# A 31-tap depthwise convolution laid out as four tokens by 32 channels, with its projections in column groups of TensorE

## The chip, the cores and the metric
The kernel runs on the 8 cores of one Trainium2 chip. Each core takes one prompt sequence of 2048 tokens and 16 sample sequences of 8 tokens, so no core waits for another in the middle. The metric is the device time of the slowest core in microseconds. A core has TensorE (PE, with weight loads PEld), VectorE (DVE), ScalarE (ACT), GpSimd (POOL) and SyncE (SP), each with its own program order, and they meet through semaphores.

## What is computed
Two layers. Each projects x to a row of 2576 columns, which four mixers share; their outputs are concatenated and projected back, and a feed-forward follows. Mixer C, which the change touches most, and the gate of mixer B:

```python
z = x @ w_in
# B: low-rank forget gate (rank 16)
log_a = log_sigmoid(z_lr @ b_gate_w2 + b_gate_b) / GATE_TAU
# C: Conformer convolution module, 256 channels, 31 taps
c_a, c_g = split(z_c, 2)
c_full = concatenate([hist_c, c_a * sigmoid(c_g)], axis=1)
y_c = silu(layer_norm(causal_dwconv(c_full, c_conv_w) + c_conv_b, c_ln_g, c_ln_b))
new_c = c_full[:, -30:]
...
x = LN(ALPHA * x + concatenate([y_a, y_b, y_c, y_d]) @ w_out)
x = LN(ALPHA * x + square(relu(x @ w_ff1)) @ w_ff2)
```

## The kernel before
The tokens of a core are worked in 8 blocks: four blocks k of 512 prompt tokens per layer. The fourth of each layer (k = 3 and 7) also holds the 128 sample tokens as a second tile t = 1. A block has a list of mixer stages (`mixer_stages`), an output projection (`op`) and a feed-forward of 32 `up` and 32 or 40 `dn` stages of 8 matmuls each. A planner (`all_stages`, `weave`) writes one order of stages for all engines: the mixer stages of block k+2 are woven into the feed-forward of block k, in proportion to the PE times in the table `PE_US`. Each engine's program walks that one order and emits its own part of each stage; what it doesn't own in a stage it skips. So an engine's queue has its own share of neighbouring stages in this order, and waits inside one stage hold up what comes behind it on that engine. Weight tiles of 1 MB are loaded by SP, each placed some 16 us of planned PE time ahead of its use.

Layout: mixer activations are channel by token (channels in partitions). `project` (it calls the helper `mms`, L801, as do most matmuls) multiplies a weight slice of up to 128 columns with 512 tokens, 8 matmuls per stage. `lr` gives the 16 gate columns (16 of the 128 columns of the array in use); `cg` and `ca` give two halves j of 128 channels each. DVE multiplies the gate into `gCb`, with 30 columns of history ahead of it. `cconv` is then, for each half j, 31 matmuls of 512 tokens against diagonal weights `diagC` (one per tap), shifted by a column each. ACT takes the result out of PSUM with the bias (L1208) and squares it, DVE casts it (L1548), and `csum` sums both over channels by matmuls with ones. `cn` is the layer norm from these sums, on 128x512 tiles: mean and square (ACT L1217, L1218), variance (DVE L1554), logarithm and exponential (ACT L1220, L1222), subtraction and scaling (DVE L1560, L1565), and silu (ACT L1227) into `ymix`, which `op` reads.

PSUM banks: three for the mixer stages in turn (pool M), one for `go`, four for `up` and `dn`. A stage waits for the bank that it takes. POOL issues the casting transfers and computes the powers -0.5 of the norms (`cNH`, L1643, L1647, L1653). At the end of blocks 3 and 7 `cout` transposes the new conv state and SP writes it out: one transfer for the prompt, sixteen for the sample.

## Time and profile before

| | us |
|---|---|
| median of 3 runs | 1954.44 |
| lowest and highest of them | 1815.11 and 2057.3 |
| span of the profiled execution, slowest core (6) | 1805.5 |
| spans of the 8 cores | 1788.5 to 1805.5 |
| PE busy | 1635.3 (91%) |
| DVE busy | 853.4 (47%) |
| ACT busy | 712.2 (39%) |
| POOL busy | 150.4 (8%) |

The span is from the first to the last instruction of the core. A busy time is the union of an engine's instruction records; matmuls are pipelined, so one record of a matmul lasts longer than the distance to the next one. PEclk is the clock that TensorE was granted, as a share of 2.4 GHz; its lower level is 0.5, 1.2 GHz.

### The profile page before, as it was taken

The page shows a single profiled execution, that of the slowest core. Times are in us where ns is not written, and L with a number is a line of the kernel's source. Part 1 is how long each engine was busy: PE and PEld are TensorE (multiplying, and loading weights), DVE is VectorE, ACT ScalarE, POOL GpSimd, SP SyncE. Part 2 cuts the span into 40 slices and gives each one's busy share as a digit, 9 for nine tenths or more (in the row PEclk, how much of TensorE's full clock was granted, in tenths as well). Part 3 has the DMA queues.
Part 4 walks back from the last instruction along what each step waited for, and adds up shares of the span by engine and source line. Part 5 has one row for each costly group of instructions (what it writes and reads, how often), then busy time and mean ns, then how long its engine had stood idle before and what let it go on. Part 6 is the DMA issues. An engine that isn't in the chain of part 4 may idle for free.

```text
span 1805.5 us, 28185 instructions; the slowest of 8 cores (1788.5 to 1805.5 us)
## 1 busy us (share of the span) xinstructions
PE 1635.3 (91%) x9238; PEld 810.5 (45%) x9238; DVE 853.4 (47%) x1796; ACT 712.2 (39%) x1314; POOL 150.4 (8%) x172
## 2 busy tenths in 40 slices
PE   5777999998986899999999998999989899999996
PEld 2333444444442444444454453454445444444453
DVE  3534535543663245653555344553525663256325
ACT  3244344352431353534452263433533342436233
POOL 1201011110110010110101001000100100000000
PEclk9888999999998999999999999999999999999998
DMA  9999678877779349997898448422753345234332
GB/s 188 217 137 218 201 136 186 181 179 225 160 146 172 85 134 250 219 180 158 267 190 168 91 146 272 157 105 92 218 184 121 110 161 197 97 123 161 125 131 82
DMA packets 103564, 296.51 MB, mean 164 GB/s; under 512 B 16960, under 2 KB 67040, under 8 KB 79328
## 3 DMA queue, kind: packets, MB, share of 16 engines
q1 hardware_dynamic: 49056, 238.72, 39.7%
q0 software_dynamic: 53664, 55.64, 25.3%
q8 instruction: 79, 1.29, 0.3%
q14 instruction: 61, 0.50, 0.1%
q10 hardware_dynamic: 704, 0.35, 0.1%
HBM read 312.88 MB, written 68.62 MB: 211 GB/s over the span
## 4 chain that ended last, share of the span: by engine, by line
PE 70%; DMA 9%; DVE 9%; issue 7%; ACT 4%; POOL 0%; DVEq 0%; another core or an unknown queue 0%; ACTq 0%; SPq 0%; POOLq 0%
PE pst L801 44%; PE pst L1051 23%; DVE s_acc L1298 3%; DMA s_fr<-w_in 2%; DMA s_mr<-wc 2%; DMA x<-s_acc 2%; DMA s_fr<-wc 1%; DMA ngs<-scr 1%; ACT s_sring L1258 1%; PE pst L1032 1%; DMA yp<-s_acc 1%; ACT L1220 1%; ACT s_ymix L1227 1%; DVE s_hbuf L1586 1%; DVE s_acc L1301 0%
## 5 line engine op out<-in xcount | busy, mean ns | idle before, releaser
L1051 PE MATMUL pst<-s_fr,s_hbuf 128*128 128x512 bf16 x2176 | 509.5, 384 | 17.4 <-DMA s_fr<-wc 13.0
L801 PE MATMUL pst<-s_xbF,s_fr 128*128 128x512 bf16 (+1 forms) x2560 | 506.2, 350 | 6.0 <-ACT s_sring L1258 5.0
L801 PEld LDWEIGHTS pst<-s_xbF,s_fr 128*128 128x128 bf16 x2560 | 229.1, 98 | 242.7 <-issue 15.7
L1051 PEld LDWEIGHTS pst<-s_fr,s_hbuf 128*128 128x128 bf16 x2176 | 210.6, 99 | 262.0 <-issue 39.3
L1258 ACT ACTIVATE s_sring<-pst 128x512 f32<-128x512 f32 x320 | 168.7, 531 | 395.8 <-PE pst L801 325.7
L801 PE MATMUL pst<-s_xbM,s_mr 128*128 128x512 bf16 (+3 forms) x1280 | 255.1, 349 | 26.5 <-ACT scr L1194 13.4
L1593 DVE SCALAR_TENSOR_TENSOR s_acc<-s_acc,pst 128x512 f32<-128x512 f32 x204 | 139.1, 685 | 204.3 <-PE pst L1051 204.1
L801 PEld LDWEIGHTS pst<-s_xbM,s_mr 128*128 128x128 bf16 (+1 forms) x1280 | 114.1, 98 | 152.3 <-issue 39.2
L1586 DVE TENSOR_TENSOR s_hbuf<-s_sring 128x512 bf16<-128x512 f32 x120 | 73.3, 611 | 151.6 <-ACT s_sring L1258 151.6
L801 PE MATMUL pst<-s_mr,s_ymix 128*128 128x512 bf16 x544 | 128.2, 384 | 5.9 <-ACT s_ymix L1227 5.9
L1261 ACT ACTIVATE s_hbuf<-s_sring 128x512 bf16<-128x512 f32 x200 | 113.1, 566 | 18.6 <-ACT s_sring L1258 0.4
L801 PE MATMUL pst<-scr,s_diagC 128*128 128x512 bf16 (+1 forms) x620 | 118.5, 349 | 0.0
L1653 POOL TENSOR_TENSOR s_fst<-s_fst,s_cNH 128x1 f32<-128x1 f32 x68 | 54.7, 804 | 723.4 <-DVE s_fst L1291 723.4
L1073 ACT ACTIVATE s_junk<-s_acc 128x512 bf16<-128x512 f32 x136 | 85.2, 626 | 59.6 <-DVE s_acc L1571 36.7
L1571 DVE SCALAR_TENSOR_TENSOR s_acc<-s_acc,pst 128x512 f32<-128x512 f32 x68 | 46.6, 686 | 99.8 <-PE pst L801 48.0
L1301 DVE SCALAR_TENSOR_TENSOR s_acc<-s_acc,s_fst,s_lng 128x1024 f32<-128x1024 f32 x68 | 87.3, 1284 | 13.1 <-DVE s_acc L1298 12.6
L1298 DVE SCALAR_TENSOR_TENSOR s_acc<-s_acc,s_fst,s_lng 128x1024 f32<-128x1024 f32 x68 | 87.3, 1284 | 1.5 <-DVE s_fst L1291 0.3
L801 PEld LDWEIGHTS pst<-s_mr,s_ymix 128*128 128x128 bf16 x544 | 53.4, 99 | 70.4 <-issue 9.4
L801 PEld LDWEIGHTS pst<-scr,s_diagC 128*128 128x128 bf16 x620 | 56.6, 97 | 59.8
L1595 DVE SCALAR_TENSOR_TENSOR s_acc<-s_acc,pst 128x512 f32<-128x512 f32 x68 | 46.7, 686 | 73.3 <-PE pst L1051 73.1
L801 PE MATMUL pst<-s_mr,s_xbM 128*128 128x256 bf16 x512 | 65.1, 283 | 9.3 <-DMA s_mr<-wc 8.7
L1548 DVE CAST scr<-scr 128x512 bf16<-128x512 f32 (+1 forms) x20 | 7.7, 387 | 127.5 <-ACT scr L1208 127.5
(164 smaller groups left out, 1233.2 us busy)
## 6 DMA issues: line engine op xcount, KB each, us to landing
s_fr<-wc SPq DMA_DIRECT2D x118, 1024.0 KB, 6.9
s_mr<-wc SPq DMA_DIRECT2D x42, 1024.0 KB, 10.8
wc<-w_ff POOLq DMA_DIRECT2D x22, 1024.0 KB, 35.6
wc<-s_fr SPq DMA_DIRECT2D x13, 1024.0 KB, 10.1
s_fr<-w_ff POOLq DMA_DIRECT2D x10, 1024.0 KB, 11.7
x<-s_acc SPq DMA_DIRECT2D x17, 512.0 KB, 4.8
s_acc<-x SPq DMA_DIRECT2D x17, 512.0 KB, 6.9
s_acc<-xp SPq DMA_DIRECT2D x16, 512.0 KB, 11.1
```

Source lines behind the costliest of these rows:

```text
L801: ins = pe.e.matmul(out, lhsT, rhs, start=start and i == 0, stop=stop and i == len(pieces) - 1, **kw)
L1051: ins = pe.e.matmul(b.c(0, 512), hidden(k, q, hc, c * 128, 128), w.c(hc * 512, 512), start=hc == 0, stop=hc == 7)
L1073: act.e.activation(junk.c(0, 512), a.c(0, 512), AF.Square, accum_out=stat(k, w, c).c(2 + ch, 1)).then_inc(*up("sq", k, w, c, ch))
L1258: act.e.activation(r.c(0, tn), bank("up", k, q, hc, t).c(0, tn), AF.Relu).then_inc(*free("up", k, q, hc, t))
L1261: act.e.activation(hidden(k, q, hc, t0, tn), r.c(0, tn), AF.Square).then_inc(*up("hid_a", k, q, hc, t))
L1298: dve.e.scalar_tensor_tensor(x.c(0, 1024), x.c(0, 1024), f.c(12, 1), g.c(0, 1024), ALU.subtract, ALU.mult).then_inc(*up("nb", k, w, c))
L1301: dve.e.scalar_tensor_tensor(x.c(0, 1024), x.c(0, 1024), f.c(14, 1), g.c(1024, 1024), ALU.mult, ALU.add).then_inc(*up("nx", k, w, c))
L1571: dve.e.scalar_tensor_tensor(x.c(0, 512), x.c(0, 512), ALPHA, bank("op", k, c, ch).c(0, 512), ALU.mult, ALU.add, accum_out=stat(k, 0, c).c ...
L1586: dve.e.tensor_tensor(hidden(k, q, hc, t0, tn), x, x, ALU.mult).then_inc(*up("hid_v", k, q, hc, t))
L1593: ins = dve.e.scalar_tensor_tensor(x.c(0, 512), x.c(0, 512), 1.0 if q else ALPHA, bank("dn", k, q, ch, c).c(0, 512), ALU.mult, ALU.add)
L1595: ins = dve.e.scalar_tensor_tensor(x.c(0, 512), x.c(0, 512), 1.0, bank("dn", k, q, ch, c).c(0, 512), ALU.mult, ALU.add, accum_out=stat(k, ...
L1653: pool.e.tensor_tensor(f.c(14, 1), f.c(13, 1), cNH.c(0, 1), ALU.pow).then_inc(*up("nr", k, w, c))
```

## The change
Tokens are grouped in fours: partition 32 r + c of a new buffer `Q` holds channel c of a group of 32 channels at token 4 u + r, u = 0..127 (a "quad" u). Eight groups g of 32 channels make the 256.

- `cg` and `ca` write this layout directly (`project_quads`): for each g and each of the 8 row blocks of the weights four matmuls of 32 weight columns, one per r, with every fourth token as the moving operand, each into its own 32 partitions of PSUM. That is 128 matmuls of 32x128 per stage instead of 8 of 128x512.
- `cconv`: the taps that connect one quad with the quads before it make a 128x128 weight `wq` per quad distance d; nine matmuls per group, with `Q` as the stationary operand, so that the result is token by channel (quad in partitions).
- the norm is now per token on rows of 256 channels: DVE adds the bias out of PSUM, bn_stats and bn_aggr per r, POOL the power -0.5, ACT the scaling; a new stage `ct` transposes back on PE, and ACT's silu with the gain writes `ymix`. `csum` is gone.
- `lr` puts its 8 matmuls into four column groups, whose sum the gate matmul (now 128 rows, `gw2` four times) forms.
- the weights `wq` are built by DVE in four stages `wq` of the first block of a layer. The history is 8 columns of quads. The conv state goes out in 32 small transfers per block 3 and 7, and the state is loaded by POOL instead of SP.
- the planner's table gets the new stages' times, so the weave changes too.

The core of the diff, in the order PE (up to `ct`), DVE, POOL, ACT, SP:

```diff
-         "cconv": 6.7, "csum": 0.87, "dv": 1.75, "du": 1.73, "sp": 0.45, "op": 1.73, "tr": 0.45, "up": 1.73, "dn": 1.73,
+         "cconv": 1.95, "ct": 0.45, "dv": 1.75, "du": 1.73, "sp": 0.45, "op": 1.73, "tr": 0.45, "up": 1.73, "dn": 1.73,
...
     for t in range(len(toks(k))):
-        out += [("cconv", k, t, 0), ("cconv", k, t, 1), ("csum", k, t), ("cn", k, t)]
+        out += [("cconv", k, t, 0), ("cconv", k, t, 1), ("cn", k, t), ("ct", k, t)]
...
+            def project_quads(stage, k, tile, c0, j):
...
+                    for g in range(4):
+                        for kc in range(8):
+                            for r in range(4):
+                                ins = pe.e.matmul(b.c(g * u, u, parts=32, p0=32 * r), w.c(kc * n + c0 + 32 * g, 32),
+                                                  xbM.ap(kc * NTX + t0 + r, [[4, u]] if t == 0 else [[4, 2], [8, 16]]), start=kc == 0, stop=kc == 7)
...
                 elif stage == "lr":
-                    project("lr", k, ("m", k, 0), 512, 16)
...
+                        for kc in range(8):
+                            ins = pe.e.matmul(b.c(0, tn, parts=32, p0=32 * (kc % 4)), w.c(kc * n + 512, 32), xbM.c(kc * NTX + t0, tn),
+                                              start=kc < 4, stop=kc >= 4)
...
                 elif stage == "cconv":
-                    mms(tview(b, 0, tn, kind), [(diagC.c((j * 31 + i) * 128, 128), cview(s.gCb, j, s.LC, 30, tn, kind, i)) for i in range(31)]
-                        ).then_inc(*full("cconv", k, t, j))
+                    for i in range(4):
+                        g = 4 * j + i
+                        for d in [1, 2, 3, 4, 5, 6, 7, 8, 0]:
+                            x = s.Q.c(g * QH + d, u) if t == 0 else s.Qs.c(g * QS + 16 * d, 32)
+                            o, n = ((d - 1) * 128, 128) if d else (1024, 64)
+                            ins = pe.e.matmul(b.c(i * 128, n, parts=u), x, wq.c(g * WQ + o, n), start=d == 1, stop=d == 0, skip_group_check=True)
...
+                elif stage == "ct":
+                    b = take(pe, "ct", k, t)
+                    pe.wait_ge(*at("cz", k, t))
+                    for j in range(2):
+                        for r in range(4):
+                            ins = pe.e.transpose(b.c((4 * j + r) * u, u), s.zt.c(r * 256 + j * 128, 128, parts=u), identb.c(0, u, parts=u))
...
                 elif stage == "cconv":
+                    dve.wait_ge(*got("cconv", k, t, j))
+                    dve.e.tensor_tensor(s.cvt.ap(j * 128, [[32, 4], [256, 4], [1, 32]], parts=u),
+                                        bank("cconv", k, t, j).ap(0, [[128, 4], [32, 4], [1, 32]], parts=u),
+                                        cbias.ap(j * 128, [[32, 4], [0, 4], [1, 32]], parts=u), ALU.add).then_inc(*free("cconv", k, t, j))
                 elif stage == "cn":
+                    for r in range(4):
+                        dve.e.bn_stats(s.bst.c(r * 6, 6, parts=u), s.cvt.c(r * 256, 256, parts=u)).then_inc(*up("cnorm", k, t, "b", r))
+                    for r in range(4):
+                        dve.wait_ge(*at("cnorm", k, t, "b", r))
+                        dve.e.bn_aggr(s.cmv.c(r * 2, 2, parts=u), s.bst.c(r * 6, 6, parts=u)).then_inc(*up("cnorm", k, t, "m", r))
+                    dve.wait_ge(*at("cnorm", k, t, "m", 3))
+                    dve.e.tensor_scalar(s.crs.c(0, 4, parts=u), s.cmv.ap(1, [[2, 4]], parts=u), 1.0, EPS, ALU.mult, ALU.add).then_inc(*up("cnorm", k, t, "v"))
+                    dve.wait_ge(*at("crs", k, t))
+                    dve.e.scalar_tensor_tensor(s.cnm.c(0, 4, parts=u), s.cmv.ap(0, [[2, 4]], parts=u), -1.0, s.crs.c(4, 4, parts=u), ALU.mult, ALU.mult
+                                               ).then_inc(*up("cnorm", k, t, "n"))
...
+                    pool.wait_ge(*at("cnorm", k, t, "v"))
+                    pool.e.tensor_tensor(s.crs.c(4, 4, parts=u), s.crs.c(0, 4, parts=u), cNH.c(0, 4, parts=u), ALU.pow).then_inc(*up("crs", k, t))
...
+                    for r in range(4):
+                        ins = act.e.activation(s.zt.c(r * 256, 256, parts=u), s.cvt.c(r * 256, 256, parts=u), AF.Identity,
+                                               bias=s.cnm.c(r, 1, parts=u), scale=s.crs.c(4 + r, 1, parts=u))
+                    ins.then_inc(*up("cz", k, t))
...
                 elif stage == "cout":
-                            for q in range(16):
-                                sp.e.dma_start(out=DAP(ncs_d, l * 480 * 256 + q * 30 * 256 + 22 * 256, [[256, 8], [1, 256]]),
+                            for j in range(2):
+                                for g in range(4):
+                                    for q in range(2):
+                                        sp.e.dma_start(out=DAP(ncs_d, l * 480 * 256 + (22 + 4 * q) * 256 + (4 * j + g) * 32,
+                                                               [[30 * 256, 16], [256, 4], [1, 32]]),
```

PE's program around the convolution of block 1, before: L801 on `s_diagC` is `cconv`, L801 on `s_onesb` is `csum`, L1051 are `dn` stages of block 0, 8 matmuls each.

```order
L801 MATMUL pst<-scr,s_diagC 128x512 x31
L1051 MATMUL pst<-s_fr,s_hbuf 128x512 x24
L801 MATMUL pst<-scr,s_diagC 128x512 x31
L1051 MATMUL pst<-s_fr,s_hbuf 128x512 x16
L801 MATMUL pst<-scr,s_onesb 128x512 x4
L1051 MATMUL pst<-s_fr,s_hbuf 128x512 x8
L801 MATMUL pst<-s_xbF,s_fr 128x512 x16
```

The same place after the change: L845 is the last `ca` stage, L1039 is `cconv`, L1108 are `dn` stages, L1048 is `ct`.

```order
L845 MATMUL pst<-s_xbM,s_mr 32x128 x128
L1108 MATMUL pst<-s_fr,s_hbuf 128x512 x8
L1039 MATMUL pst<-s_wq,scr 128x128 x8
L1039 MATMUL pst<-s_wq,scr 128x64
...
L1108 MATMUL pst<-s_fr,s_hbuf 128x512 x8
L1048 MATMUL pst<-s_cmask,scr 128x128 x8
L1108 MATMUL pst<-s_fr,s_hbuf 128x512 x8
```

The two halves of the convolution now stand together, and `ct`, which waits for the norm, has one `dn` stage ahead of it; before, `csum` had two, and waited for a cast and a square only. (In blocks 2, 4 and 5 it is also one, in block 3 one for each tile, in block 6 two, in block 7 two `up` stages for the first tile and two `dn` for the second.)

DVE's program at the norm of block 1, after: L1624 is the bias out of PSUM, L1669 the eviction of a `dn` stage, L1633 to L1640 the norm.

```order
L1624 TENSOR_TENSOR scr<-pst,s_cbias 128x4x4x32 x2
L1669 SCALAR_TENSOR_TENSOR s_acc<-s_acc,pst 128x512
L1633 BN_STATS scr<-scr 128x6 x4
L1636 BN_AGGR scr<-scr 128x2 x4
L1638 TENSOR_SCALAR scr<-scr 128x4
L1640 SCALAR_TENSOR_TENSOR scr<-scr 128x4
L1669 SCALAR_TENSOR_TENSOR s_acc<-s_acc,pst 128x512
```

The eviction of the `dn` stage that covers `ct` stands ahead of bn_stats in blocks 1 and 3; in blocks 2, 4 and 5 the norm's DVE operations come before it.

## Rows read from the trace of the kernel before

**Rows 1.** The page: the span, and busy time of each engine.
```profile
span 1805.5 us, 28185 instructions; the slowest of 8 cores (1788.5 to 1805.5 us)
PE 1635.3 (91%) x9238; PEld 810.5 (45%) x9238; DVE 853.4 (47%) x1796; ACT 712.2 (39%) x1314; POOL 150.4 (8%) x172
```

**Rows 2.** The page: the chain that ended last, share of the span by engine.
```profile
PE 70%; DMA 9%; DVE 9%; issue 7%; ACT 4%; POOL 0%; DVEq 0%; another core or an unknown queue 0%; ACTq 0%; SPq 0%; POOLq 0%
```

**Rows 3.** Timeline of PE, block 1: start us, us, then what ran, count.
```profile
227.72 5.34 PE L1051 MATMUL pst<-s_fr,s_hbuf 128*128 128x512 bf16 x24
232.90 6.87 PE L801 MATMUL pst<-scr,s_diagC 128*128 128x512 bf16 x31
239.60 3.62 PE L1051 MATMUL pst<-s_fr,s_hbuf 128*128 128x512 bf16 x16
```

**Rows 4.** Groups of PE by form: count, busy us and mean ns, idle before.
```profile
L801 PE MATMUL pst<-scr,s_diagC 128*128 128x512 bf16 x496 | 109.7, 379 | 0.0
L801 PE MATMUL pst<-scr,s_onesb 128*128 128x512 bf16 x32 | 8.2, 379 | 1.0 <-DVE scr L1548 1.0
L801 PE MATMUL pst<-s_xbM,s_mr 128*16 128x512 bf16 x64 | 18.6, 443 | 9.4 <-DMA s_mr<-wc 6.3 <-DMA s_mr<-w_in 3.2
L801 PE MATMUL pst<-s_xbM,s_mr 128*128 128x512 bf16 x944 | 221.2, 379 | 3.3 <-ACT scr L1119 2.5 <-DMA s_mr<-wc 0.4 <-DVE scr L1405 0.2
```

**Rows 5.** Timeline of PE: transposes of 128 columns, and four matmuls of 64.
```profile
103.95 0.61 PE L841 MATMUL pst<-s_cmask,s_row 128*128 128x128 bf16 x8
...
78.19 0.28 PE L930 MATMUL pst<-scr 128*128 128x64 bf16 x4
```

**Rows 6.** Timeline around L966 (four column groups), and its starts in 50 ns slices.
```profile
557.19 0.59 PE L801 MATMUL pst<-s_xbF,s_fr 128*128 128x512 bf16 x2
557.71 0.60 PE L966 MATMUL pst<-scr 128*32 128x64 bf16 x32
558.32 1.89 PE L801 MATMUL pst<-s_xbF,s_fr 128*128 128x512 bf16 x8
...
557.70:557.75 0.05, 0.04 (x4) 0.04 (x8) 1.00 2.25 184
557.75:557.80 0.05, 0.05 (x12) 0.05 (x16) 1.00 2.77 102
557.80:557.85 0.05, 0.05 (x16) 0.05 (x16) 1.00 0.24 41
```

**Rows 7.** Timeline of PE: 16 matmuls in two column groups after a wait, and the next.
```profile
1434.15 0.64 PE L1012 MATMUL pst<-s_wsT,scr 128*64 128x128 bf16 x16 [0.52 <-DVE scr L1496]
1434.72 1.90 PE L1051 MATMUL pst<-s_fr,s_hbuf 128*128 128x512 bf16 x8
```

**Rows 8.** Timeline of PE: one half of the sample convolution, block 7.
```profile
1563.33 2.24 PE L801 MATMUL pst<-scr,s_diagC 128*128 128x128 bf16 x31
```

**Rows 9.** Groups of DVE, POOL and ACT by form.
```profile
L1405 DVE TENSOR_TENSOR scr<-pst,s_cmask 128x512 bf16<-128x512 f32 x34 | 23.3, 687 | 22.6 <-PE pst L912 22.6
L1476 DVE BATCH_NORM_STATS2 scr<-scr 128x6 f32<-128x256 f32 x34 | 12.9, 418 | 36.4 <-ACT scr L1181 36.4
L1479 DVE BATCH_NORM_AGGREGATE scr<-scr 128x2 f32<-128x6 f32 x34 | 5.9, 174 | 0.6
L1485 DVE TENSOR_SCALAR scr<-scr 128x4 f32<-128x4 f32 x6 | 1.3, 216 | 0.2 <-issue 0.2
...
L1647 POOL TENSOR_TENSOR scr<-scr,s_cNH 128x4 f32<-128x4 f32 x6 | 6.8, 1128 | 2.7 <-DVE scr L1485 2.4
...
L1154 ACT ACTIVATE scr<-s_Sbd 128x256 bf16<-128x256 f32 x8 | 3.3, 414 | 0.0
```

**Rows 10.** Waits of PE: for what, us in total, times, longest; the first from 120 us on.
```profile
PE pst L801 <- DVE scr L1548: 4.1, 2, 3.7
...
117.34 4.90 PE L801 MATMUL pst<-s_mr,s_ymix 128*128 128x512 bf16 x12 [5.86 <-ACT s_ymix L1227]
```

**Rows 11.** Timeline: two waits of PE; windows: PE, PEld, DVE, ACT, POOL busy, PEclk, DMA share, GB/s.
```profile
538.46 0.59 PE L941 MATMUL pst<-s_cmask,scr 128*128 128x128 bf16 x4 [4.73 <-DVE scr L1430]
635.56 0.45 PE L1000 MATMUL pst<-s_ident,scr 128*128 128x128 f32 x1 [4.59 <-ACT scr L1234]
...
539.00:546.00 7.00, 3.90 (x16) 1.90 (x16) 4.51 (x9) 0.00 (x0) 0.00 (x0) 0.57 1.05 246
636.00:641.00 5.00, 5.00 (x15) 1.73 (x13) 0.69 (x1) 0.28 (x1) 0.00 (x0) 0.54 0.10 24
```

**Rows 12.** Timeline of SP's queue at the end of block 3.
```profile
636.47 6.03 SPq L1745 DMA_DIRECT2D ncs<-scr  x16
643.58 0.35 SPq L1694 DMA_DIRECT2D s_fr<-wc  x1
```

More of the change, by code:

```diff
@@ L16 @@
 EPS = 1e-5
-NCV = 77
+NCV = 13
+U4 = 128
+QH = 8 + U4
+QS = 16 * 10
+WQ = 8 * 128 + 64
 NSB = 4
@@ L153, in us_of @@
         t *= 1.25
-    if stage[0] == "cconv" and stage[2] == 1:
-        t = 1.8
     return t
@@ L576, in __init__ @@
         self.rsd = r2.take(NCH * 2, F32)
+        self.wv = r2.take(8 * 34, F32) if k % NSB == 0 else None
 def DAP(t, off, dims):
@@ L794, in cview, with quads, normed @@
             return buf.ap(j * L + shift, [[1, n]]) if kind == "p" else buf.ap(j * L + H + 512 + shift, [[H + 8, 16], [1, 8]])
+        def quads(k, t):
+            return U4 if t == 0 else 32
+        def normed(k, t):
+            return read("ct", k, t)
         def tensor(pe):
@@ L814, in project @@
                         ).then_inc(*full(stage, k, *key, t))
+            def project_quads(stage, k, tile, c0, j):
+                n = wcols(tile)
+                w = wbuf(tile)
+                for t, (t0, tn, kind) in enumerate(toks(k)):
+                    u = quads(k, t)
+                    b = take(pe, stage, k, j, t)
+                    pe.wait_ge(*landed(tile))
+                    for c in range(t0 // 128, (t0 + tn) // 128):
+                        pe.wait_ge(*read("turn", k, c))
+                    for g in range(4):
[3 more added lines that the diff above has]
+                                                  xbM.ap(kc * NTX + t0 + r, [[4, u]] if t == 0 else [[4, 2], [8, 16]]), start=kc == 0, stop=kc == 7)
+                    ins.then_inc(*full(stage, k, j, t))
             def project_rows(stage, k, tile, c0, p):
@@ L843, in tensor @@
                 elif stage == "lr":
-                    project("lr", k, ("m", k, 0), 512, 16)
+                    tile = ("m", k, 0)
+                    n, w = wcols(tile), wbuf(tile)
+                    pe.wait_ge(*at("zero"))
+                    for t, (t0, tn, kind) in enumerate(toks(k)):
+                        b = take(pe, "lr", k, t)
+                        pe.wait_ge(*landed(tile))
+                        for c in range(t0 // 128, (t0 + tn) // 128):
+                            pe.wait_ge(*read("turn", k, c))
+                        for kc in range(8):
+                            ins = pe.e.matmul(b.c(0, tn, parts=32, p0=32 * (kc % 4)), w.c(kc * n + 512, 32), xbM.c(kc * NTX + t0, tn),
+                                              start=kc < 4, stop=kc >= 4)
+                        ins.then_inc(*full("lr", k, t))
                 elif stage == "gate":
-                    pe.wait_ge(*at("gw2", l))
+                    pe.wait_ge(*at("gw2", l, 3))
                     for t, (t0, tn, kind) in enumerate(toks(k)):
@@ L970, in tensor @@
                     pe.wait_ge(*at("stc", k))
-                    for grp in range(4):
-                        for j in range(2):
-                            b = take(pe, "cst", k, grp, j)
-                            pe.e.transpose(b.c(0, 120), s.stcst.ap(grp * 256 + j * 128, [[1, 128]], parts=120),
-                                           ident32.ap(0, [[1, 120]], parts=120)).then_inc(*full("cst", k, grp, j))
+                    for j in range(2):
+                        b = take(pe, "cst", k, j)
+                        for g in range(4):
+                            for grp in range(4):
+                                for r in range(4):
+                                    o = 0 if r >= 2 else 1
+                                    ins = pe.e.matmul(b.ap(g * 128 + grp * 32 + o, [[8, 4], [1, 8 - o]], parts=32, p0=32 * r),
+                                                      s.stcst.c(grp * 256 + j * 128 + g * 32, 32, parts=120),
+                                                      identb.ap(4 * o + r - 2, [[30, 4], [4, 8 - o]], parts=120), start=True, stop=True)
+                        ins.then_inc(*full("cst", k, j))
@@ L1674, in sync @@
                         sp.wait_ge(*got("gate", k - 1, 0))
-                    sp.e.dma_start(out=gw2.c(0, 128, parts=16), in_=DAP(gw2_d, l * 16 * 128, [[128, 16], [1, 128]])).then_inc(*up16("gw2", l))
+                    else:
+                        sp.wait_ge(*at("gz"))
+                    for j in range(4):
+                        sp.e.dma_start(out=gw2.c(0, 128, parts=16, p0=32 * j), in_=DAP(gw2_d, l * 16 * 128, [[128, 16], [1, 128]])
+                                       ).then_inc(*up16("gw2", l, j))
                 elif stage == "dl":
@@ L1812, in _cvec, with _cwv @@
     return out
+def _cwv(inp):
+    w = np.asarray(inp["c_conv_w"], np.float32)
+    out = np.zeros((2, 4, 32, 8, 34), np.float32)
+    for s in range(4):
+        for n in range(34):
+            d, r = (n // 4 + 1, n % 4) if n < 32 else (0, n - 32)
+            i = 4 * d - 2 - r + s
+            if 0 <= i < 31:
+                out[:, s, :, :, n] = w[:, i].reshape(2, 8, 32).transpose(0, 2, 1)
+    return np.ascontiguousarray(out.reshape(2, 128, 8 * 34))
 def _dbt(inp):
```

307 lines of the change are left out of this document (162 added, 145 removed).

## The prediction
> **What bounds the kernel now.** I read the page first, then the chain that ended last, then the timeline of TensorE around the convolution, then the waits. The page gives a span of 1805.5 us with PE busy 91% of it, DVE 47%, ACT 39% [rows 1]. The chain that ended last is 70% PE; DMA and DVE have 9% each [rows 2]. So PE time saved is time saved, as long as PE doesn't stand still for it somewhere else. The timeline of block 1 shows why the convolution matters: 31 matmuls of 128x512 in 6.87 us, twice per block, with feed-forward matmuls directly before and after and no idle [rows 3]. One matmul's record lasts 0.38 us, so (6.87 - 0.38) / 30 = 216 ns lie between two starts. That is the price of 512 columns at full clock.
>
> **What the change takes off PE, per block of 512 tokens.** 62 convolution matmuls, 4 column sums, 8 of lr and 32 of cg and ca, all of 512 columns [rows 4]: 106 x 216 ns = 22.9 us.
>
> **What it adds, per block.** Three prices are needed.
> - A full-array matmul of 128 columns: 8 transposes in 0.61 us, one record 0.22, so 56 ns apart; of 64 columns: (0.28 - 0.19) / 3 = 29 ns [rows 5].
> - Four matmuls in four column groups: of the 16 of 32x64 that begin at 557.71, 4 are under way in the first slice of 50 ns, 12 in the second and all 16 in the third [rows 6]: 8 start within one slice, four per 25 ns. Four side by side cost about what one matmul of 64 columns costs, and I take its 29 ns. It isn't a queue filled beforehand: after a wait for DVE, 16 matmuls in two column groups still came (0.64 - 0.22) / 15 = 28 ns apart, half of 56 [rows 7].
> - Going into and out of column groups: two matmuls of 512 columns from 557.19 are fed in by 557.62, and the first small one starts at 557.71; the last small one starts 0.19 before the end of the records at 558.31 and feeds 0.03, and the next large one starts at 558.32 [rows 6]: 0.09 going in and 0.17 coming out. I take 0.2 us per stage, as the place of rows 7 has 0.09 on the way out.
>
> cg and ca: 4 stages x 32 sets of four x 56 ns = 7.2 us (6.9 before). lr: two sets of four with 512 columns, 0.4. The convolution: 64 matmuls x 56 + 8 x 29 ns = 3.8 us (13.4 before). ct: 8 transposes, 0.45. Five stages in column groups: 1.0. Together 12.9 us, so a block saves 10.0 us and eight blocks 80 us. The two blocks with sample tokens add a set of four per small projection piece (128 x 29 - 32 x 56 ns = 1.9 us) and give back some of it in cst and the 128-column convolution (67 ns each before, [rows 8]): +2 us for both.
>
> The rule against this in the Trainium skill is in "TensorEngine Tiling (Array Packing)", Key Properties: changing the tiling mode drains the engine. The 0.2 us per stage is what the trace shows of it.
>
> **Where PE will stand still.** The column sums waited only for a cast; the new transposes, ct, wait for the whole norm, and ct stands close behind the convolution. In the order of block 1 there is one feed-forward stage of 8 matmuls (1.73 us) between them. The chain that ct waits for, from the end of the last convolution matmul, with the nearest rows [rows 9]: DVE adds the bias out of PSUM 0.69; four bn_stats 4 x 0.38 (12.9 / 34); four bn_aggr 4 x 0.17; a small tensor_scalar 0.21; POOL's pow 1.11 (128x4); a small DVE operation 0.2; four ACT activations of 128x256 4 x 0.41; six hand-overs of about 0.1. That is 6.8 us. PE is covered for 1.7, so it waits 5.1 us. In blocks 1 and 3 DVE also has the eviction of that feed-forward stage ahead of bn_stats in its queue, and cannot run it before the stage is done: 1.7 us more, 6.8 us of waiting. Blocks 6 and 7 have two stages as cover, with evictions ahead of the norm in the queue: about 5.1 again. Counting the second chains of the two sample blocks there are nine such waits: 2 x 6.8 + 7 x 5.1 = 49 us. Of the waits for the old column sums 4.1 us go away [rows 10]. Block 0 had its norm exposed before too: PE stood still 5.86 us ahead of the output projection [rows 10]; I take that as unchanged.
>
> What is queued behind the waiting ct on PE is the feed-forward stage and all behind it; DVE and ACT have nothing to evict then, so nothing else moves.
>
> The waits also cost clock. After the wait of 4.73 us at 538.46 the granted clock is 0.57 over the next 7 us, after that of 4.59 us it is 0.54 while PE was busy all 5 us [rows 11]; that is the level of 1.2 GHz instead of 2.4 for most of it, about 2.3 us lost. I take 2 us per wait: 18 us.
>
> **The rest.** DVE's building of the diagonals is replaced by as many operations of about the same length, later in the first block of a layer. ACT loses ten activations and a table load per block and gains six activations; it isn't the bound, so nothing. SP: the outputs of the conv state were one transfer and sixteen in 6.03 us of SP time, with a weight tile's load behind them [rows 12]; now there are 32, so the tile comes some 5.6 us later; with 16 us planned ahead of its use most is covered; +5 us for both sample blocks.
>
> **Sum.** -80 + 2 + 49 - 4 + 18 + 5 = -10 us. The profiled execution has 1805.5 us of span; the lowest run, 1815.11, lies 9.6 above it, and the median of the three runs shown, 1954.44, is 139 us higher for reasons that this profile doesn't show. Made against the profiled execution: 1815 - 10 = 1805 us. That of such a saving in PE work only an eighth arrives is the point of this forecast.
>
> **Rivals.**
> - *The chain ahead of ct is much shorter or covered.* For it: DVE and ACT are half idle, and small operations overlap. Against it: each step waits for the one before, and each duration is a row. With half of the wait and no loss of clock: -80 + 2 + 25 - 4 + 5 = -52, 1763 us.
> - *Reading every fourth token halves the rate.* The quads' moving operand steps by four elements; no matmul of this trace does that. Below: nothing, at 56 ns. Above: the nearest row is the sample convolution, in runs of 8 elements, 67 ns for 128 columns instead of 56 [rows 8], where the odd shifts must cost most; if each element took the time of two, 128 x 56 ns = 7.2 us more per block, 57 in all: 1862 us. I take 56, as most of the penalty in that row is for the runs, which quads don't have. The Trainium skill ("SBUF — State Buffer", Door 1: The DMA port swizzle) says that strides are free as long as two elements lie in one 16-byte line, which a step of four bf16 just meets; by it the sum stays as it is.
> - *The column groups don't overlap in long runs* (the one that ends well slower): 512 small matmuls per block one after another, 56 ns each, are 28.7 us instead of 7.2: +21.5 per block, +172, 1977 us. For it: the trace has at most 32 of them in a row and the quads have 128. It decides from about 26 ns per small matmul on (then +6 per block). Against it: rows 6 and 7. The Trainium skill ("TensorE: Matmul & The Clock Gate", Wait — 56ns, not 53.3ns?) speaks of about 62 ns per matmul with hardware decode off, which would end in this same place; the 29 ns per set of four speaks against it here.
>
> **How the numbers follow.** The forecast 0.55 (its own range 1785 to 1835: waits of 4 to 6 us, 0 to 3 us of clock each, +10 if the first two blocks' saving is lost to their DMA waits), the covered chain 0.21, the halved rate 0.14, no overlap 0.10. What this kernel's measurement can tell from no change is about 2%, 36 us. Faster by more: nearly all of the covered chain and a little of the forecast's lower tail, 0.23. Slower: no overlap, most of the halved rate, a little tail, 0.23. Within 2%: 0.54. The range for 8 in 10 runs from 1757 (the covered chain's middle) to 1866 (the halved rate).
>
> **What would show it.** In the profile after: 128 matmuls of 32x128 in about 1.9 us per stage (7.4 if they don't overlap, 3.7 at half rate); 72 convolution matmuls in 3.8 us; a wait of PE at the ct line ended by ACT, nine times, 5 to 7 us each and half clock behind them; PE's busy time down by 60 us or more while the span hardly moves. The prediction is wrong if the waits at ct sum to less than 25 us, or the stages of cg and ca take over 3 us.

## The result, and the profile after

The changed kernel is slower: its median is 1980.8 us beside 1884.8 us for the kernel before in the same comparison. Both medians hold executions in which four of the cores show a lower granted clock than the other four, whatever the kernel, so all ratios are formed without the executions in which this is plain. The ratio is then 1.0555 (95% interval 1.0507 to 1.0603). One per cent is 18 us (the kernel before takes 1814 us), so the change costs about 100 us where 10 were to be saved, and the time lies above the forecast's range.

The page of the kernel after: span, granted clock of the core shown, busy time of the engines, the chain that ended last, and the queue that carries instructions (packets, MB).

```profile
span 1908.8 us, 38256 instructions; the slowest of 8 cores (1883.9 to 1908.8 us)
...
core 4: 1908.8 us, clock 0.943
...
PE 1648.8 (86%) x14230; PEld 907.8 (48%) x14416; DVE 856.5 (45%) x1850; ACT 678.9 (36%) x1252; POOL 161.9 (8%) x184
...
PE 68%; DMA 9%; issue 9%; DVE 8%; ACT 2%; SPq 2%; POOL 1%; DVEq 0%; ACTq 0%; POOLq 0%
...
q8 instruction: 119, 1.95, 0.4%
```

Beside [rows 1] PE is not busy 60 us less, but 13.5 us more, and has some 5,000 more matmuls. Beside [rows 2] "issue" (time in which an engine waits for nothing that the profile shows) went from 7% to 9%, and SP's queue from nothing to 2%.

What PE waits for in the kernel after (us in total, times, longest):

```profile
PE pst L1048 <- ACT scr L1269: 52.7, 10, 6.5
PE pst L845 <- issue: 29.0, 14, 4.7
...
PE pst L1039 <- issue: 8.6, 2, 6.1
```

The first line is the wait at ct that the forecast priced at 49 us. The other two are new: PE stands still at the projections of cg and ca (L845) and at the convolution (L1039), and no semaphore is what it waits for.

The timeline of PE at the convolution of block 2, after:

```profile
374.87 3.94 PE L845 MATMUL pst<-s_xbM,s_mr 128*32 128x128 bf16 x128
378.97 1.67 PE L1108 MATMUL pst<-s_fr,s_hbuf 128*128 128x512 bf16 x7 [0.16 <-issue]
...
380.92 3.92 PE L845 MATMUL pst<-s_xbM,s_mr 128*32 128x128 bf16 x128
...
390.69 2.08 PE L1039 MATMUL pst<-s_wq,scr 128*128 128x128 bf16 x36
...
394.33 2.07 PE L1039 MATMUL pst<-s_wq,scr 128*128 128x128 bf16 x36
...
403.38 1.01 PE L1048 MATMUL pst<-s_cmask,scr 128*128 128x128 bf16 x8 [5.25 <-ACT scr L1269]
```

The convolution does what was forecast: 36 matmuls in 2.08 us where 31 took 6.87 [rows 3]. But a projection stage takes 3.94 us, not 1.9. One record is 0.295 us long here, and the stage is 32 sets of four side by side, so (3.94 - 0.295) / 31 = 118 ns lie between two sets, where 56 were forecast.

The same kernel in the first block (last column: idle before):

```profile
93.25 2.43 PE L845 MATMUL pst<-s_xbM,s_fr 128*32 128x128 bf16 x76 [1.10 <-issue]
...
100.19 2.71 PE L845 MATMUL pst<-s_xbM,s_fr 128*32 128x128 bf16 x85 [2.78 <-issue]
...
103.38 1.34 PE L845 MATMUL pst<-s_xbM,s_fr 128*32 128x128 bf16 x37
...
108.25 2.86 PE L845 MATMUL pst<-s_xbM,s_fr 128*32 128x128 bf16 x91 [3.53 <-issue]
```

A stage is 128 matmuls (52 + 76, 43 + 85, 37 + 91), and the standstills fall inside it, where the code has no wait. The clue is in the queue of instructions: 79 packets in the kernel before, 119 now. 1.95 MB / 119 is 16 KB each. The 40 packets more go with the 10,170 matmuls and weight loads of PE that the page has more (28,646 against 18,476), about 254 to a packet. Two of the experiments below confirm it: with 5,120 and 7,680 of these instructions fewer, their pages have 99 and 89 packets, 256 instructions to each.

So two theories stood beside the wait at ct: the step of four in the moving operand halves the rate, and PE asks for instructions faster than they are brought.

### The profile page after: what moved, and what is told of

It reads as the page before. It is cut to its first block, busy times and chain, and to the rows that moved or that the text cites. A ratio compares the mean times of both kernels' runs of the same rounds, so it can differ in the third digit from the quotient of the medians.

```text
span 1908.8 us, 38256 instructions; the slowest of 8 cores (1883.9 to 1908.8 us)
## 1 busy us (share of the span) xinstructions
PE 1648.8 (86%) x14230; PEld 907.8 (48%) x14416; DVE 856.5 (45%) x1850; ACT 678.9 (36%) x1252; POOL 161.9 (8%) x184
## 3 DMA queue, kind: packets, MB, share of 16 engines
q8 instruction: 119, 1.95, 0.4%
## 4 chain that ended last, share of the span: by engine, by line
PE 68%; DMA 9%; issue 9%; DVE 8%; ACT 2%; SPq 2%; POOL 1%; DVEq 0%; ACTq 0%; POOLq 0%
PE pst L817 33%; PE pst L1108 21%; PE pst L845 7%; DVE s_acc L1357 3%; DMA s_fr<-w_in 2%; DMA s_mr<-wc 2%; PE pst L1039 2%; DMA x<-s_acc 2%; DMA s_fr<-wc 2%; ACT scr L1269 1%; SPq L1841 1%; SPq L1833 1%; PE pst L1089 1%; POOL scr L1728 1%; SPq L1835 1%
## 5 line engine op out<-in xcount | busy, mean ns | idle before, releaser
L1108 PE MATMUL pst<-s_fr,s_hbuf 128*128 128x512 bf16 x2090 | 509.2, 391 | 25.1 <-DMA s_fr<-wc 17.2
L1108 PEld LDWEIGHTS pst<-s_fr,s_hbuf 128*128 128x128 bf16 x2176 | 211.7, 100 | 264.8 <-issue 52.0
L1669 DVE SCALAR_TENSOR_TENSOR s_acc<-s_acc,pst 128x512 f32<-128x512 f32 x204 | 139.8, 686 | 278.2 <-PE pst L1108 277.7
L817 PE MATMUL pst<-s_xbM,s_mr 128*128 128x512 bf16 (+1 forms) x899 | 180.3, 348 | 4.5 <-ACT scr L1176 1.3
L845 PE MATMUL pst<-s_xbM,s_mr 128*32 128x128 bf16 (+1 forms) x4608 | 128.3, 283 | 21.8 <-issue 21.6
L845 PEld LDWEIGHTS pst<-s_xbM,s_mr 128*32 128x32 bf16 x4608 | 117.9, 114 | 33.0 <-issue 32.1
L817 PEld LDWEIGHTS pst<-s_xbM,s_mr 128*128 128x128 bf16 x912 | 82.8, 98 | 93.1 <-issue 10.0
L1269 ACT ACTIVATE scr<-scr 128x256 bf16<-128x256 f32 (+1 forms) x40 | 20.7, 588 | 168.1 <-DVE scr L1640 168.1
## 6 DMA issues: line engine op xcount, KB each, us to landing
s_fr<-w_ff POOLq DMA_DIRECT2D x10, 1024.0 KB, 11.6
```

The source lines that it names most:

```text
L817: ins = pe.e.matmul(out, lhsT, rhs, start=start and i == 0, stop=stop and i == len(pieces) - 1, **kw)
L845: ins = pe.e.matmul(b.c(g * u, u, parts=32, p0=32 * r), w.c(kc * n + c0 + 32 * g, 32), xbM.ap(kc * NTX + t0 + r, [[4, u]] if t == 0 else [ ...
L1108: ins = pe.e.matmul(b.c(0, 512), hidden(k, q, hc, c * 128, 128), w.c(hc * 512, 512), start=hc == 0, stop=hc == 7)
L1669: ins = dve.e.scalar_tensor_tensor(x.c(0, 512), x.c(0, 512), 1.0 if q else ALPHA, bank("dn", k, q, ch, c).c(0, 512), ALU.mult, ALU.add)
```

## Experiments on the projections: the step and the number of instructions

**Contiguous columns.** One edit: the moving operand loses its step of four.

```diff
-  xbM.ap(kc * NTX + t0 + r, [[4, u]] if t == 0 else [[4, 2], [8, 16]]), start=kc == 0, stop=kc == 7)
+  xbM.c(kc * NTX + t0 + r * u, u), start=kc == 0, stop=kc == 7)
```

> The changed kernel, but the small matmuls of cg and ca read 128 neighbouring tokens instead of every fourth one (same number and size of matmuls; the tokens land in other places, so mixer C's values are not the reference's). Theory 1 (the step of four elements halves the rate at which the moving operand is read): a stage of 128 matmuls goes from 3.93 us to about 2.0 us, the kernel gets 45 to 60 us shorter than the changed one (about 1850 us of span), a little less than 59 because instructions are then wanted faster and the waits called issue (45 us in all) grow. Rival (such a long run of small matmuls is limited by the rate at which PE gets through weight load and matmul, 28 ns per pair): stage and time stay as they are, within 5 us.

Measured: ratio 1.045 (1.0432 to 1.0469), 19 us less than the changed kernel. Neither of the two expected times fits. The timeline of this kernel in block 2 tells why:

```profile
369.15 1.69 PE L845 MATMUL pst<-s_xbM,s_mr 128*32 128x128 bf16 x107
372.62 0.49 PE L845 MATMUL pst<-s_xbM,s_mr 128*32 128x128 bf16 x21 [1.78 <-issue]
...
384.96 1.01 PE L845 MATMUL pst<-s_xbM,s_mr 128*32 128x128 bf16 x57
388.25 2.04 PE L845 MATMUL pst<-s_xbM,s_mr 128*32 128x128 bf16 x71 [2.29 <-issue]
```

107 matmuls are 27 sets, begun in 1.69 us less a record of 0.233: 1.457 / 26 = 56 ns per set, the forecast's price. The rate did double. Then PE ran dry in the middle of the stage. Over the run:

```profile
PE pst L845 <- issue: 72.6, 25, 9.1
...
PE pst L1039 <- issue: 8.2, 2, 7.8
```

72.6 us beside 29.0 after. The busy time of the projections by form (count, busy us and mean ns, idle before), first in the changed kernel, then with contiguous columns:

```profile
L845 PE MATMUL pst<-s_xbM,s_mr 128*32 128x128 bf16 x3584 | 111.7, 295 | 12.9 <-issue 12.8
...
L845 PE MATMUL pst<-s_xbM,s_mr 128*32 128x32 bf16 x1024 | 18.4, 239 | 8.8 <-issue 8.8
...
L845 PE MATMUL pst<-s_xbM,s_fr 128*32 128x128 bf16 x512 | 16.4, 295 | 7.4 <-issue 7.4
```

```profile
L845 PE MATMUL pst<-s_xbM,s_mr 128*32 128x128 bf16 x3584 | 65.0, 233 | 31.2 <-issue 31.2
...
L845 PE MATMUL pst<-s_xbM,s_fr 128*32 128x128 bf16 x512 | 12.9, 277 | 15.2 <-issue 15.2
...
L845 PE MATMUL pst<-s_xbM,s_mr 128*32 128x32 bf16 x1024 | 11.1, 184 | 26.2 <-issue 26.2
```

The sums are 146.5 and 89.0 us: the records lose 57.5 us, and 44 of them come back as standstill. The windows over the four projection stages of block 2 (us, then PE busy with its count, PEld with its count, DVE, ACT, POOL, clock, DMA share, GB/s), of this kernel:

```profile
369.00:391.00 22.00, 16.27 (x566) 11.79 (x568) 9.81 (x20) 1.79 (x3) 2.56 (x2) 0.94 0.50 109
```

and of the changed kernel:

```profile
368.00:391.00 23.00, 22.19 (x564) 17.69 (x566) 9.30 (x20) 1.79 (x3) 2.56 (x2) 1.00 0.58 118
```

1,134 instructions in 22 us, or 52 per us, is what was brought; in both windows the instruction queue shows five packets. The changed kernel used up 49 per us and was nearly always fed there. What limits the supply to this rate, no run shows.

**Few instructions, contiguous.** Per stage 32 matmuls of 512 columns instead of 128 of 128: as many columns for PE, a quarter of the instructions.

```diff
-                    for g in range(4):
-                        for kc in range(8):
-                            for r in range(4):
-                                ins = pe.e.matmul(b.c(g * u, u, parts=32, p0=32 * r), w.c(kc * n + c0 + 32 * g, 32), ...
+                    for kc in range(8):
+                        for r in range(4):
+                            ins = pe.e.matmul(b.c(0, 4 * u, parts=32, p0=32 * r), w.c(kc * n + c0 + 32 * r, 32),
+                                              xbM.c(kc * NTX + t0, tn), start=kc == 0, stop=kc == 7)
```

> The changed kernel, but each stage of cg and ca is 32 matmuls of 32x512 (four column groups, contiguous tokens) instead of 128 of 32x128: the same array time as in the run with neighbouring tokens (8 sets x 216 ns = 1.73 us against 32 x 56 ns = 1.8 us) with a quarter of the instructions; mixer C's values are not the reference's. Theory 2 (the waits called issue at these stages are PE waiting for its instructions to be fetched): they fall from 29 + 9 us to under 5 us, and the kernel is 30 to 50 us shorter than the run with neighbouring tokens, 85 to 110 shorter than the changed kernel. Rival (these waits have another cause, the switch into column groups or a semaphore): they stay, and the time is within 10 us of the run with neighbouring tokens.

Measured: 0.9927 (0.9911 to 0.9944), 95 us less than with 128 matmuls, well over the 30 to 50 expected. Of PE's wait of this kind at the projections hardly anything is left:

```profile
PE pst L844 <- issue: 0.6, 2, 0.4
```

**Few instructions, step of four.**

```diff
-                                              xbM.c(kc * NTX + t0, tn), start=kc == 0, stop=kc == 7)
+                                              xbM.ap(kc * NTX + t0 + r, [[0, 4], [4, u]] if t == 0 else ...), start=kc == 0, stop=kc == 7)
```

> Like e3_few (32 matmuls of 512 columns in four column groups for each projection of cg and ca), but the moving operand reads every fourth element (128 of them, the same four times over), as the changed kernel does; what cg and ca hold is not the reference's. No stage is short of instructions here, so the step stands alone. Theory (every fourth bf16 element halves the rate): a set of four of 512 columns takes 430 to 460 ns instead of 216, 8 sets in 32 stages and the sample tile's 8 make 55 to 65 us over e3_few: 1856 to 1866 us. Rival (the 114 ns of the changed kernel came of the short matmuls or of the switches between column groups, not of the step): within 8 us of e3_few's 1801.

Measured: 1.0354 (1.0275 to 1.0432), 77 us more than without the step. Not all of it is the step. In the profiled execution cores 4 and 5 took 1863.9 and 1866.5 us at a granted clock of 0.931 and 0.927, but cores 2 and 3 took 1830.2 and 1840.6 us at 0.957 and 0.955, with the same program. In the kernel without the step cores 2 and 3 took 1771.1 and 1789.9 us (0.953 and 0.949), which is 59 and 51 us less. On these two cores the step keeps PE busy 69 and 65 us longer, and takes 10 and 14 us off its waits. Over all executions, the groups of four cores with a mean clock of 0.952 or more have their slowest core at 1846 to 1850 us, 1.024 of the kernel before taken in the same way, or 57 us more than without the step. So the step alone costs some 50 to 60 us. One stage of each, first contiguous, then at a step of four, each with its group by form:

```profile
338.72 1.91 PE L844 MATMUL pst<-s_xbM,s_mr 128*32 128x512 bf16 x32
...
L844 PE MATMUL pst<-s_xbM,s_mr 128*32 128x512 bf16 x896 | 54.7, 386 | 0.4 <-issue 0.4
```

```profile
352.94 3.86 PE L844 MATMUL pst<-s_xbM,s_mr 128*32 128x512 bf16 x32
...
L844 PE MATMUL pst<-s_xbM,s_mr 128*32 128x512 bf16 x896 | 107.2, 633 | 0.0
```

This is the step alone: no stage is short of instructions, and a set of four takes (3.86 - 0.633) / 7 = 461 ns instead of (1.91 - 0.386) / 7 = 218 (633 and 386 ns are one record). Reading every fourth bf16 element costs TensorE half its rate and a little more. The rule in the Trainium skill ("SBUF — State Buffer", Door 1: The DMA port swizzle), that strides are free while two elements lie in one 16-byte line, would leave this step free. It doesn't hold for this read: 118 ns against 56 for a set of four of 128 columns.

This kernel and the changed one differ in the number of instructions alone (and a little in the sample tile). With the 1.024 it is 1.0555 - 1.024, or 57 us; by the ratio of 1.0354 it would be 36. The waits of the changed kernel fit the larger number: 29.0 and 8.6 us of standstill, and at most 18 us for its lower clock (0.945 on average over its cores, against 0.953). So the shortage costs some 55 to 65 us at half rate; at full rate, where PE asks for twice as many instructions, it costs 95.

**Half as many.** 64 matmuls of 256 columns per stage, contiguous.

```diff
-                    for g in range(4):
+                    for g in (0, 2):
...
-  ins = pe.e.matmul(b.c(g * u, u, parts=32, p0=32 * r), ...
+  ins = pe.e.matmul(b.c(g * u, 2 * u, parts=32, p0=32 * r), w.c(kc * n + c0 + 32 * g, 32), xbM.c(kc * NTX + t0 + g * u, 2 * u), ...
```

> Like e1_contig and e3_few, contiguous columns, but 64 matmuls of 256 columns for each projection of cg and ca (e1_contig has 128 of 128, e3_few 32 of 512); the columns' contents are not the reference's. The three have the same TensorE columns. Theory (PE runs out of instructions only where more are asked for than come, a fetch of 256 every 4 to 5 us): 128 instructions with the weight loads in 1.8 us and then stages of 16 each in between just about keep up, so most of e3_few's gain stays: 1802 to 1820 us, waits called issue at the projections under 15 us. Rival (each instruction has a fixed price): two thirds of the way from 1895 to 1801, 1832 us.

Measured: 1.0065 (1.0022 to 1.0107). This interval, 1815 to 1831 us, begins inside the theory's range and ends just short of the rival's 1832, so by itself it decides little. The groups of four cores at a clock of 0.948 or more have their slowest core at 1797 to 1806 us, 0.998 of the kernel before, which is on the theory's side. The waits say the same:

```profile
PE pst L845 <- issue: 6.7, 3, 4.0
PE pst L1021 <- issue: 6.3, 2, 4.6
```

Half the instructions take away nine tenths of the standstill at the projections (72.6 to 6.7 us), which fits a supply with a limit and not a price for each instruction. The stages in between, 16 instructions in 1.7 us, give the supply time to catch up.

## Experiments on the wait at ct

**ct later.** One number in the planner, so that 3 to 8 feed-forward stages stand between the norm and ct instead of one.

```diff
 def room_of(stage):
+    if stage[0] == "cn":
+        return 9.0
```

> The changed kernel, but the planner leaves room of 9 us for the norm, so that 3 to 8 feed-forward stages stand between the last convolution half and ct instead of one or two. Theory: the waits of PE at ct (52.7 us in ten) fall below 10 us and the clock lost behind them comes back: 55 to 75 us shorter than the changed kernel. Rival (the waits only move, because the other mixer stages are pushed closer together and wait for DVE and ACT instead): less than 25 us shorter, with other waits up by 30 us.

Measured: 1.031 (1.0284 to 1.0337), 44 us less than the changed kernel. The waits fell as far as expected, the time by less than the 55 to 75 us. The wait at ct:

```profile
PE pst L1050 <- ACT scr L1271: 9.2, 4, 4.9
```

43 us of waiting are gone, in a kernel that is still short of instructions (its issue wait grew from 29.0 to 46.3 us).

**Both.** The few instructions and ct later together.

> e3_few with ct put 3 to 8 projection stages behind cn as in e2_ct_late; the columns' contents are not the reference's. If the two costs stand beside each other (the waits at ct, and the shortage of instructions with the step), the 40 to 45 us that e2_ct_late won over the changed kernel are won here again: 1755 to 1765 us. Rival (e2_ct_late won partly because the stages of FF that it puts ahead of ct let the fetch catch up): 1775 us or more.

Measured: 0.9681 (0.9605 to 0.9757), 1753 us, 45 us less than few instructions alone. The groups of four cores at a clock of 0.962 or more have their slowest core at 1735 to 1744 us, 0.964 of the kernel before and 52 us less. The two costs stand beside each other. A new wait appeared in its sample block, once, for an ACT instruction that stands behind the output transfer of the state `ngs`:

```profile
PE pst L846 <- ACT scr L1256: 21.0, 1, 21.0
```

Between the few-instruction kernel and this one the mean clock of the slowest core rises from 0.946 to 0.962; (1 - 0.946) x 1795 - (1 - 0.962) x 1741 = 31 us is the most that this can be worth, beside the 44 us of waits.

## Experiments on the smaller terms

**Fewer output transfers.** Of the 32 small transfers of the conv state only the last of each 16 is left, so part of that output isn't written.

> The changed kernel, but of the 16 small transfers of the prompt's conv state only the last two are issued, and of the 16 of the sample's only the last (the rest of these outputs is left out). They take SP 20.6 us (683.6 to 704.2) in block 3, and three weight tile loads stand behind them. Theory 3: the waits for tiles after them (4.8 us at 706 and its neighbours) go, 8 to 20 us shorter. Rival (other loads ahead cover it): within 4 us.

Measured: 1.0506 (1.0475 to 1.0536). The middle is 9 us lower, but the intervals overlap. What the transfers do is seen in the changed kernel's SP queue at the end of block 3:

```profile
683.60 0.94 SPq L1833 DMA_DIRECT2D ncp<-scr  x1
684.59 0.68 SPq L1835 DMA_DIRECT2D ncp<-scr  x1
...
696.74 7.38 SPq L1841 DMA_DIRECT2D ncs<-scr  x16
704.21 1.82 SPq L1787 DMA_DIRECT2D s_fr<-wc  x3
```

The weight tile is issued 20.6 us after the first of them, not 11.6 (the 6.03 of [rows 12] and the 5.6 that I added), and PE then waits 4.80 us for `s_fr`.

**The gate's part undone.** In the few-instruction kernel, lr's 8 matmuls run one after the other again.

```diff
-  ins = pe.e.matmul(b.c(0, tn, parts=32, p0=32 * (kc % 4)), ..., start=kc < 4, stop=kc >= 4)
+  ins = pe.e.matmul(b.c(0, tn, parts=32), ..., start=kc == 0, stop=kc == 7)
```

> e3_few with the second part of the change undone: the low-rank gate's first product runs its 8 matmuls of 512 columns one after the other in one column group instead of four at a time; the columns' contents of cg and ca are not the reference's. TensorE is busy 18.6 us at this product in the kernel before and 5.8 us in the changed one. Theory (the forecast's term of 1.3 us for each of 8 blocks): 9 to 14 us longer than e3_few, ratio 0.998 to 1.001. Rival (the time was covered by the waits for the weight tile that stand there in both kernels): within 3 us of e3_few, ratio 0.991 to 0.995.

Measured: 0.9989 (0.9962 to 1.0016), 11 us more than the few-instruction kernel. The second part of the change earns about what the forecast gave it (1.3 us in each of 8 blocks); the tile waits that stand before it didn't swallow it. The ends of the two intervals lie 3 and 19 us apart, so that it earns something is settled, and how much only roughly.

## Versions that keep the convolution and drop the costs

If the loss lies in how cg and ca are projected, project them as before (8 matmuls of 512 columns) and let another engine move the product into four tokens by 32 channels. Then the small output transfers aren't needed either.

```diff
-                    project_quads("ca", k, ("m", k, 3), a[0] * 128, *a)
+                    project("ca", k, ("m", k, 3), a[0] * 128, 128, *a)
...
-                            dve.e.scalar_tensor_tensor(s.Q.ap(j * 4 * QH + 8, [[QH, 4], [1, 128]]), ...
+                        for g in range(4):
+                            for r in range(4):
+                                o, d = s.Q.c((j * 4 + g) * QH + 8, 128, parts=32, p0=32 * r), [[4, 128]]
+                                ins = dve.e.scalar_tensor_tensor(o, sg.ap(r, d, parts=32, p0=32 * g), 1.0, ca.ap(r, d, parts=32, p0=32 * g), ...
```

> Computes the reference's result with the changed kernel's convolution, rows normed token by token and gate, but cg and ca are projected as in the kernel before (8 matmuls of 512 columns, channels in the partitions), and VectorE, which multiplies gate and value anyway, writes them into four tokens by 32 channels with 16 small instructions instead of one. The small output transfers are those of the kernel before. Theory (what the changed kernel lost lies in the projections by column groups and their instructions): about e3_few less the 8 us of the transfers if VectorE's 16 instructions are hidden, 1790 to 1805 us; if they are not hidden (0.2 to 0.25 us each by the nearest short ones, 3 to 4 us after the second projection, once in each of 8 blocks) up to 1830. Rival (the loss is in the convolution itself): 1870 or more.

Measured: 1829.7 and 1835.8 us in the two lowest executions, beside a median of 1807.1 for the kernel before, 1.3 to 1.6% above it; there is no interval for it. That is the upper end of what was expected (up to 1830) and far from the rival's 1870. VectorE's small products (x256 in the groups by form) and what PE waits for:

```profile
L1612 DVE SCALAR_TENSOR_TENSOR scr<-scr,pst 32x128 bf16<-32x128 f32 x256 | 94.7, 370 | 4.1 <-PE pst L817 0.9
```

```profile
PE pst L1048 <- ACT scr L1268: 53.3, 10, 7.9
PE pst L1039 <- DVE scr L1612: 35.4, 12, 5.9
```

I had put 0.2 to 0.25 us on such an instruction; it takes 0.37, and 16 of them 5.9 us. The shortage is gone, and a wait at the convolution has taken its place.

**One product, then copies on two engines, and ct later.**

```diff
+                        dve.e.scalar_tensor_tensor(sg.c(0, tn), sg.c(0, tn), 1.0, ca.c(0, tn), ALU.add, ALU.mult).then_inc(*free("ca", k, j, t))
...
+                                if (g + r) % 2 == 0:
+                                    ins = dve.e.tensor_copy(o, i)
...
+                                if (g + r) % 2:
+                                    ins = act.e.activation(o, i, AF.Copy)
```

> e8_scatter with two edits; computes the reference's result. VectorE multiplies gate and value in one instruction of 128x512 and the 16 moves into four tokens by 32 channels are plain copies, eight on VectorE and eight on ScalarE; and ct stands 3 to 8 stages behind cn as in e2_ct_late. Theory (e8_scatter's 45 us of waits at the convolution are VectorE's 16 instructions of 370 ns, 5.9 us, one after the other): 0.69 us and eight copies of about 0.2 to 0.25 us on two engines take 2.5 us, so the waits at the convolution fall to 10 to 20 us, and ct's from 53 to under 12: 1765 to 1785 us, 0.977 to 0.988 of the kernel before. Rival (the copies from f32 at a step of four cost as much as the products did, and ScalarE's are queued behind FF's activations): waits at the convolution stay above 30 us, 1790 us or more.

Measured: 0.9751 (0.966 to 0.9842).

```profile
L1635 DVE CAST scr<-scr 32x128 bf16<-32x128 f32 x128 | 34.0, 266 | 3.1
```

```profile
L1274 ACT ACTIVATE scr<-scr 32x128 bf16<-32x128 f32 x128 | 54.6, 427 | 35.1 <-DVE scr L1629 33.8
```

```profile
PE pst L827 <- ACT scr L1265: 21.7, 1, 21.7
...
PE pst L1050 <- ACT scr L1274: 17.3, 6, 3.8
```

ScalarE's eight copies (8 x 0.427 = 3.4 us) end last; PE waits 17 us for them in six places, as the theory had it. The first line is the sample block again: tanh of cg writes scratch that the transfer of `ngs` still reads.

**The convolution a little later as well.**

```diff
+    if stage[0] == "ca" and stage[2] == 1:
+        return 7.0
```

> e9_moves_late with the convolution itself put one or two stages of FF later behind the projection ca, where the order has any. Theory (what is left of the waits at the convolution is the moves' latency): its waits fall under 8 us, 8 to 12 us less than e9_moves_late. Rival (the first block and the sample blocks carry them, where no stage of FF can be put between): within 5 us of e9_moves_late.

Measured: 0.9831 (0.9731 to 0.9932). The wait at the convolution falls from 17.3 to 6.8 us, as expected, but nothing is gained; the intervals of the two overlap, so whether it loses isn't settled.

**Ten copies on VectorE, six on ScalarE**, with ct later and the convolution where it was.

```diff
-                                if (g + r) % 2 == 0:
+                                if (4 * g + r) % 8 not in (1, 4, 6):
```

> e9_moves_late with ten of the 16 copies on VectorE (266 ns each there) and six on ScalarE (427 ns each); computes the reference's result. If the waits at the convolution (17 us in e9_moves_late, all on ScalarE's eight copies, 3.4 us) are what ScalarE is late by, 0.68 us of product and 2.7 us of copies now end as ScalarE's 2.6 us do: 0.7 us earlier in each of 8 blocks, 4 to 6 us; 1760 to 1775 us, ratio 0.966 to 0.98, within e9_moves_late's interval, so this is above all its time again, more closely. Rival (e9_moves_late's 0.975 was luck of two undisturbed runs): ratio above 0.985.

Measured: 0.9687 (0.9668 to 0.9707), 1757 us. This is the fastest kernel here that computes the reference: 3.1% below the kernel before and 8.7 points below the changed one. The mean clock of its slowest core is 0.961, and its wait at the convolution is

```profile
PE pst L1050 <- DVE scr L1635: 10.3, 6, 2.6
```

## Why the prediction was wrong

*PE work removed: right.* The convolution's stages cost what was forecast (2.08 us for 36 matmuls), ct took its place, and the kernel with few instructions and a late ct shows most of it: 58 to 65 us saved (0.968, or 0.964 by the cores at the higher clock), where the forecast's own terms without the waits at ct and their clock make -80 + 2 - 4 + 5 = -77 us.

*The price of a set of four in cg and ca: the step that failed.* "4 stages x 32 sets of four x 56 ns". The rows behind the 56 ns ([rows 5], [rows 6]) all had contiguous columns. At a step of four a set takes 118 ns, and the step alone costs some 50 to 60 us. The forecast named this case and priced it right from the trace (7.2 us more per block, 57 in all; the records of L845 differ by 57.5 us), but gave it 0.14, because the nearest row showed a small penalty and most of that was put down to something else.

*What the forecast had nowhere: the supply of instructions.* It counted what 128 matmuls per stage cost PE's array and not that each comes with a weight load and has to be brought. The term isn't in the sum at all. With 29.0 and 8.6 us of standstill and 55 to 65 us by the experiment, this is the second half of the miss; without it even the forecast with the rate halved, 1862 us, falls short of the time measured. The rival "column groups don't overlap in long runs" looked at the same place for the wrong reason: they do overlap (56 ns for a set of four through 107 matmuls), until the instructions are used up.

*The waits at ct: right.* Ten waits, 52.7 us, the longest 6.5, against nine, 49 us, 5 to 7 each. (The steps of its chain add up to 6.65 us and not to 6.8, which makes it 48.) Moving ct later gave 44 us, and 45 to 52 in the kernel with few instructions.

*The clock behind them: too small.* The mean fell from 0.971 to 0.943; (1 - 0.943) x 1909 - (1 - 0.971) x 1805 = 56 us is the most this can cost, against 18. The comparison of few instructions with and without late ct puts up to 31 us on the waits at ct; that the rest belongs to the new standstills is likely and not shown. How much of it counts, I can't tell apart.

*lr: about right*, 11 us for 10.4, within 3 to 19. *SP: right in kind*; 20.6 us of queue instead of 11.6, and about 9 us of time instead of 5, a difference that its intervals don't settle.

The sum of the known parts: -10 as forecast, +114 for the step and the shortage together (1.0555 - 0.9927, with the clock that they cost, about half of it each), +4 each for ct and SP, gives +112, against +100 measured. The parts were measured in different surroundings, and I don't read more into the 12.

## What to carry to other kernels

- A price per instruction is valid for its access pattern. If no row of the trace has the step that the change introduces, the two ends of its cost deserve about equal chances, and a small kernel with just that step is worth more than an argument.
- Count instructions per microsecond, weight loads included. Here PE was fed at about 50 per us; stages of 128 small matmuls with their loads asked for 70 (256 in 3.66 us, at half rate) to 140 (at full rate), and making the matmuls longer at equal work gave 95 us. Standstills inside a stage, released by nothing, are its sign.
- A layout change can be worth having and its placing not: the same convolution is 5.5% slower than before when the projections produce its layout, and 3.1% faster when VectorE and ScalarE do and the transposes stand where the norm has had time to end.

## What the runs showed of the hardware

- A moving operand at a step of four bf16 elements runs at half rate, for 128 and for 512 columns (118 and 461 ns for a set of four, 56 and 218 contiguous).
- Instructions of TensorE came in packets of 16 KB, 256 to each, five in the 22 us of a starved stretch. With contiguous operands PE stood still for 72.6 us at the projections with 128 matmuls per stage, 6.7 with 64, 0.6 with 32.
- Copies and products of 32 partitions at a step of four are dear for their size: 128 elements took VectorE 370 ns (two operands, one in PSUM) or 266 (copy from f32), and ScalarE 427, while a product of 128 partitions and 512 contiguous elements takes 675.
- A small transfer of strided pieces holds SP's queue: 0.63 to 0.94 us each for the 16 of the prompt's state, 7.38 / 16 = 0.46 us for those of the sample's; before the change the sample's took 6.03 / 16 = 0.38.
